# VectorE's order of formed weight operands and bank adds in the first FFN group

## The diff under test

At c = 1, kb = 1, that is in the last block of each of the two column blocks of the second half of D_FF, the last three formed operands are made before the adds of the first half's banks and the modulation of the next group's tile, and no longer behind them. The name in a few words ("makes all four, and then adds") means this order. Nothing else differs; the same instructions run on the same engines.

```diff
                 for d in range(2):
                     for kb in range(2):
                         dve_form_b(e, c, d, kb, 0)
+                        dve_form_b(e, c, d, kb, 1)
                         if c == 1 and kb == 1:
                             dve_add0(e, d, 1 - d)
                             dve_front2(e, 0, 2 + d, 4 * (1 - d) + 2)
-                        dve_form_b(e, c, d, kb, 1)
                         if c == 1 and kb == 0:
                             dve_front2_stats(e, 0, 2 + d)
```

## The computation

```python
u2 = (_layer_norm(x1) * (1.0 + scale2) + shift2).astype(dt)
h = jnp.square(jax.nn.relu(jnp.einsum('btd,df->btf', u2, w_ff1)))   # 2048 -> 8192
f = jnp.einsum('btf,fd->btd', h, w_ff2)                              # 8192 -> 2048
x2 = (_layer_norm(DEEPNORM_ALPHA * x1 + gate2 * f) * ln2_g + ln2_b).astype(dt)
```

## Baseline

| | |
|---|---|
| time, median of 3 runs | 3904.8 us |
| the profiled execution | 3905.5 us, its slowest core's span 3904.0 us |
| PE busy | 3585.7 us, 92% of the span |
| DVE busy | 1720.0 us, 44% |
| ACT busy | 1663.1 us, 43% |
| DMA, mean over the span | 218 GB/s in packets |
| mean granted TensorE clock, all cores | 0.970 to 0.975 |

### Profiler output for the unedited kernel

The page is one execution under the profiler, slowest core; times in us unless marked ns, Lnnn a source line. Parts: engine busy times, 40 slices in busy tenths (PEclk is TensorE's granted clock), DMA queues, the critical chain, the costliest instruction groups (busy, mean ns, idle before and its releaser), DMA issues.

```text
span 3904.0 us, 62472 instructions; the slowest of 8 cores (3866.2 to 3904.0 us)
## 1 busy us (share of the span) xinstructions
PE 3585.7 (92%) x21869; PEld 1931.8 (49%) x21869; DVE 1720.0 (44%) x2784; ACT 1663.1 (43%) x2761; POOL 558.8 (14%) x462
## 2 busy tenths in 40 slices
PE   3788999999998887999999989999999999999996
PEld 3334444333333332344444475757676666667663
DVE  4367766111232222268435373356335542555246
ACT  3246776888776665732112032232223231323120
POOL 0001110100000000056000133003200230023003
PEclk8889999999999998999999999999999999999998
DMA  9948887993999998756997779688877887788876
GB/s 179 198 94 150 171 159 125 167 150 71 138 155 142 146 136 118 140 213 238 295 281 259 259 257 323 243 280 301 307 264 261 292 305 266 269 313 284 288 251 234
DMA packets 253077, 851.36 MB, mean 218 GB/s; under 512 B 55992, under 2 KB 152728, under 8 KB 170984
## 3 DMA queue, kind: packets, MB, share of 16 engines
q1 hardware_dynamic: 145672, 649.00, 49.3%
q0 software_dynamic: 107104, 198.37, 32.0%
HBM read 875.74 MB, written 176.23 MB: 269 GB/s over the span
## 4 chain that ended last, share of the span: by engine, by line
PE 71%; DMA 9%; DVE 8%; ACT 6%; issue 4%; POOL 1%; another core or an unknown queue 0%; SPq 0%; DVEq 0%; ACTq 0%; POOLq 0%
PE ps L1093 20%; PE ps L1129 15%; PE ps L850 6%; PE ps L997 6%; PE ps L1023 5%; PE ps L899 5%; PE ps L866 5%; PE ps L745 2%; DVE big L1541 2%; PE ps L874 2%; DMA big<-wsc 2%; DMA big<-x1s 2%; ACT big L1363 2%; DMA big<-xs 1%; PE ps L731 1%
## 5 line engine op out<-in xcount | busy, mean ns | idle before, releaser
L1093 PE MATMUL ps<-big 128*128 128x256 bf16 x7168 | 787.7, 273 | 12.0 <-DMA big<-wsc 12.0
L1129 PE MATMUL ps<-big 128*128 128x512 bf16 x3584 | 787.6, 381 | 11.2 <-DMA big<-wsc 5.3
L1093 PEld LDWEIGHTS ps<-big 128*128 128x128 bf16 x7168 | 702.4, 98 | 98.1 <-issue 12.3
L1363 ACT ACTIVATE big<-ps,big 128x1024 bf16<-128x1024 f32 x584 | 631.1, 1113 | 187.7 <-PE ps L850 184.7
L1129 PEld LDWEIGHTS ps<-big 128*128 128x128 bf16 x3584 | 351.1, 98 | 436.5 <-issue 27.6
L850 PE MATMUL ps<-big 128*128 128x512 bf16 x1168 | 354.4, 385 | 59.6 <-ACT big L1363 57.8
L866 PE MATMUL ps<-big 128*128 128x512 bf16 x1168 | 352.3, 384 | 6.6 <-ACT big L1342 6.4
L745 PE MATMUL ps<-big 128*128 128x512 bf16 x1504 | 346.5, 385 | 0.2
L899 PE MATMUL ps<-big 128*128 128x512 bf16 x1280 | 311.6, 384 | 8.9 <-DVE big L1810 8.9
L2100 DVE TENSOR_TENSOR big<-ps,big 128x512 f32<-128x512 f32 x188 | 119.4, 685 | 442.8 <-PE ps L1129 395.5
L1023 PE MATMUL ps<-big 128*128 128x512 bf16 x1024 | 223.4, 381 | 7.5 <-DMA big<-wsc 7.5
(11 more groups left out here) (186 smaller groups left out, 3711.0 us busy)
## 6 DMA issues: line engine op xcount, KB each, us to landing
big<-wsc SPq DMA_DIRECT2D x256, 1024.0 KB, 8.2
big<-wts SPq DMA_DIRECT2D x192, 1024.0 KB, 7.4
wsc<-w_ff POOLq DMA_DIRECT2D x32, 2048.0 KB, 43.4
big<-xs SPq DMA_DIRECT2D x48, 1024.0 KB, 12.2
wts<-big SPq DMA_DIRECT2D x48, 1024.0 KB, 7.9
big<-x1s POOLq DMA_DIRECT2D x36, 1024.0 KB, 9.5
big<-w_mod POOLq DMA_DIRECT2D x32, 1024.0 KB, 23.6
x1s<-big SPq DMA_DIRECT2D x20, 1024.0 KB, 9.7
```

The source lines that it names most:

```text
L1093: x = e.matmul(o, lhsT=w[:, kc, j * 128:(j + 1) * 128], rhs=uq[U_SIDE[q]][:, kc, :], start=(q in ("P1", "P2", "P4", "P5") and j % 2 == 0 a ...
L1129: x = e.matmul(PSB[bank], lhsT=hq[H_SIDE[q]][:, 8 * kb + kc, t * 128:(t + 1) * 128], rhs=w[:, kc, :], start=(q in ("P1", "P2", "P5", "P4") ...
L1363: e.activation(out=PTe[i % 4], in_=ps2(2 * (i % 2)), func=AF.Exp, bias=ebias[:, 0:1], scale=ATT_SCALE).then_inc(s_ex, 1)
```

## On the chip

The kernel needs nearly the same time, 0.47% less.

| | before | after |
|---|---|---|
| time, undisturbed runs | 3901.2 to 3904.8 us (3 runs) | 3882.7 to 3890.8 us (5 runs) |
| median of these | 3903.9 us | 3885.7 us |
| ratio, 95% interval | | 0.9953 (0.9934 to 0.9971) |

The kernel became faster by 0.47%, some 18 us (3903.9 - 3885.7 = 18.2; the interval gives 11 to 26 us), and the interval lies wholly on that side. 3887 us was forecast, from 3904.8 us. Undisturbed runs are those in which neither half of the chip ran at a lower granted clock than the other; only such runs are compared.

A forecast was written before the change was run, and what follows sets the result against it. TensorE was taken to bound the kernel; 19.5 us of closed gaps less about 2 us of new waiting gave 17 to 18 us off its chain, so 3904.8 - 17.5 = 3887 us, range 3879 to 3897 us.

The forecast's parts named there:

- The load waits for the second form, which is behind the adds: Last block of each column block: the load into B12's buffer waits for the second form; VectorE idles 26.14 and 14.57 us.
- Both gaps close, 19.5 us: TensorE's two waits for a raw weight unit, 7.48 and 12.02 us, should both close with all forms ahead of the adds.
- The load is issued late, and lands 12.5 and 13.6 us later: Loads into B12's buffer, issued at 2191.72 and 2257.05, land when TensorE's gaps end, 12.5 and 13.6 us later.
- The adds stay where they are, since the fourth form ends some 8 us after B12 is used and the adds can't start for 14 us: On VectorE: buffer wait 5.3 us plus 2.3 us of form end before the adds can start, so adds and transposes stay.
- adds held behind the fourth form: Both blocks: buffer free late, adds some 13 us late, TensorE loses 26 us against 17.5 won, about 3913 us; no own chance.
- 1 to 3 us of new waiting before the third product behind the second gap: After the second gap VectorE must finish adds, four token sums and a formed unit before TensorE's third product: 1 to 3 us.

## Afterwards

### Why the forecast time was met, and which steps of the prediction failed

The forecast was 3887 us and the kernel took 3885.7 us. The mechanism was seen rightly: the second form of the block held back the load of a raw weight, and both gaps closed once it was moved. What failed is the sum that led to the time. It took 19.5 us for the gaps, about 2 us of new waiting behind them, and nothing for TensorE's slow clock behind a gap. On core 4, from which it was read, the stretch (defined below) shows 19.5 us of gaps, 4.3 us of new waiting and 2.7 us of clock, 17.9 us in all; over the eight cores it shows 15.6 us, 2.8 us and 2.4 us, 15.2 us in all. So the new waiting and the clock were mis-sized on that core, the gaps were too large for the other cores, and the errors cancel. Beside that, the step that priced the fourth form was too low, and the time that the load took was put down to the load alone. That the total came so near is in part luck: of the 18 us of the whole kernel the stretch explains 15.

**What caused the gain.** Before, TensorE stood still for a raw weight unit at the end of both column blocks, 5.8 us and 9.8 us as means of the eight cores, and it does not after the change. The load of that unit goes into the buffer of B12, the first weight unit of the block, and three things stood in front of it, in this order: VectorE's adds and its part of the next tile; the second form of the block, which was behind them in its program; and the two stores of 1 MB that SyncE issues right ahead of the load. Before, core 4, first block (the load itself follows at 2191.72):

```profile
2185.31 1.06 PE L663 MATMUL ps<-big 128*128 128x128 bf16 x16
...
2190.89 0.80 SPq L2644 DMA_DIRECT2D wts<-big  x2
```

The runs price them one by one, by the stretch from the first second matmul of group 0 to the first copy of product P6 in group 1 (mean of 8 cores):

| kernel | stretch, us | step |
|---|---|---|
| before | 371.5 | |
| second form early; its stores and the load still held until the adds and the tile are done | 366.1 | -5.4 |
| second form and stores early, load alone still held | 359.0 | -7.1 |
| second form, stores and load early | 359.3 | +0.3 |
| all four forms early: the change | 356.2 | -3.1 |

The steps add up to the 15.3 us of the change; each is the price in this order of undoing, from one profiled execution of each kernel, and not all on the same chip. The largest is the two stores ahead of the load. The lateness that is then left to the load, until the adds and the tile are done, costs nothing that these runs resolve: with it two cores still waited 3.1 and 3.4 us for a raw weight, but they then waited 2.8 and 2.3 us for VectorE's first formed unit of the next group, in place of 6.3 us. With the change in the first of the two blocks alone the stretch was 363.3 us, so each block brings its own part (8.2 and 7.1 us).

The time of the whole kernel moved by 18 us, the interval from 11 to 26 us. From the end of the stretch to the last second matmul the cores took 1583.5 us in place of 1587.8 us. Whether that 4 us is anything was not tested; the cores of the profile after differ there by 22 us among themselves.

**Point by point.**

*The load waits for the second form, which is behind the adds.* Right. With only that form moved, both gaps closed on all eight cores.

*Both gaps close, 19.5 us.* The mechanism was right, the size was that of the slowest core, where the gaps were 7.5 and 12.0 us. The mean was 15.6 us, and core 5 had 12.0 us. The load was issued 6.4 us behind the transposes in both blocks of all eight cores; what differs is how long it then took, 9.2 to 13.9 us until TensorE could start (mean 11.1 us), with 12.5 and 13.6 us on core 4.

*The load is issued late, and lands 12.5 and 13.6 us later.* The issue was late, but this landing was taken as what a load takes, and it was what a load takes behind two stores. With the second form early, the load held back until the adds and the tile were done (3.4 us behind the transposes) and the stores sent ahead of time, TensorE never had to wait for it past 8.3 us after the issue, on any core. With the stores held too, so that they went out 0.8 us ahead of the load, it was 9.2 to 13.1 us, with a mean of 10.8 us. The trace before had it: ahead of the burst of stores and loads the 16 DMA engines did nothing at all. Windows of core 4 (window, length, busy time and instructions of PE, PEld, DVE, ACT and POOL, granted clock, DMA share, GB/s):

```profile
2176.00:2190.80 14.80, 14.80 (x82) 7.22 (x81) 6.79 (x13) 2.90 (x8) 4.95 (x4) 1.00 0.00 1
2191.70:2204.20 12.50, 5.03 (x24) 2.07 (x23) 6.24 (x7) 0.00 (x0) 4.92 (x4) 0.85 1.00 296
```

The rows have 14.8 us with a share of 0.00, while the first formed operand lay ready and the second could have been made, then 12.5 us with a share of 1.00, and the gap at its end. The Trainium skill, "DMA: Bandwidth & Descriptors", section "Issuing engines are not separate DMA queues", says that transfers run on the same 16 DMA engines and interleave with each other. The traces fit this: the DMA share is 1.00 while stores and load are under way, and with two stores issued 0.8 us ahead the landing went from at most 8.3 us to a mean of 10.8 us. They do not tell interleaving from one transfer behind the other.

*The adds stay where they are, since the fourth form ends some 8 us after B12 is used and the adds can't start for 14 us.* Too optimistic. In the first block of the slowest core after the change it ended at 2172.93, 12.3 us after SyncE issued the stores at 2160.67; in the second it ended at 2230.96, 11.2 us after the stores at 2219.80, and the adds followed at once, just in time for the transposes. On one core the transposes waited 2.0 us for the adds of the first block. The estimate took 5.3 us from a store's issue to the next form, seen in a neighbouring block; here it was 10.0 us (2160.67 to 2170.64), with a DMA share of 1.01 in the window from 2160.7 to 2177. The rival that was told ahead of the result, adds held behind the fourth form, is real: with the load held back by hand and all forms ahead of the adds, each core waited 4.8 to 8.8 us for the adds, and the stretch was 364.0 us.

*1 to 3 us of new waiting before the third product behind the second gap.* This wait, for VectorE's first formed unit of the next group (the ring form), is 4.3 us on all cores. It was 1.8 us before as a mean, so 2.5 us are new; on core 4, from which the forecast read, there had been none. VectorE's chain sets it: last adds, four token sums, the formed unit. With the third and fourth form put back behind the first adds, and so into that chain, it was 6.3 us.

*Left out: the clock.* After both gaps on core 4 the granted clock was at half for some us, and this was in no term. Stretches of TensorE before, core 4 (window, length, busy time and matmuls, granted clock, DMA share, GB/s):

```profile
2196.74:2204.20 7.46, 0.00 (x0) 0.76 0.96 233
2204.21:2207.60 3.39, 3.39 (x9) 0.53 1.00 396
2207.60:2211.00 3.40, 3.40 (x18) 1.00 0.98 369
```

Nine matmuls in 3.39 us, and then 18 in 3.40 us: after 7.46 us of standing still the granted clock is 0.53, close to the level of 1.2 GHz, and then 1.00, that of 2.4 GHz. The Trainium skill, "TensorE: Matmul & The Clock Gate", section "What's actually happening", tells of two states, half and full rate, by how busy the array has been; the trace agrees. With the same matmuls, TensorE's busy time in the stretch fell from 353.8 to 351.4 us, so 2.4 us of the 15.3 are put down to this term (2.7 us on core 4).

So 19.5 - 2 was the sum forecast. As means, 15.6 (gaps) - 2.8 (2.5 for the ring form, 0.3 for the adds) + 2.4 (clock) = 15.2 is what the stretch shows, against 15.3 measured. On core 4 it is 19.5 - 4.3 + 2.7 = 17.9, and its stretch went from 373.3 to 355.4 us, which is 17.9 as well. The total was near because the gaps of the slowest core stood for all, and because the waiting taken too small and the clock left out nearly cancel.

### What to carry to other kernels

When a load into a reused buffer is late, follow everything that stands in front of its issue, and price what is issued right ahead of it as well: here two stores of 1 MB right ahead of the load cost more (7.1 us over two places) than the second form's place behind the adds did by itself (5.4 us), though only the form's early place lets the stores go early. An engine that idles ahead of a wait in its program, with ready work behind that wait, is the place to look: before the change VectorE of core 4 had stood for 26 us and the DMA engines for 15 us when the burst of stores and loads came. And take the size of a gap from all cores, not from the slowest alone, with the half-rate matmuls behind it (2.4 us here).

### What the runs showed of the hardware

- A load of 1 MB let TensorE start at most 8.3 us after its issue when the stores had gone out well ahead of it (second form and stores early, load held), and 9.2 to 13.1 us after it when two 1 MB stores were issued 0.8 us earlier (stores held too). From a store's issue to the form that needs its buffer it was 10.0 us with the DMA engines full (after the change, 2160.67 to 2170.64), and 4.0 us when they had been idle (before, 2190.89 to 2194.85).
- After a gap of TensorE of 4.2 us the granted clock read 0.50. After the change, core 2, the wait for the ring form and what follows (window, length, PE busy and matmuls, granted clock, DMA share, GB/s):

```profile
2248.60:2252.80 4.20, 0.00 (x1) 0.83 0.07 31
2252.89:2256.30 3.41, 3.41 (x17) 0.50 0.00 0
2256.30:2260.00 3.70, 3.70 (x27) 0.74 0.00 0
```

- VectorE's bf16 forms of 128x4096 took 3.08 and 3.10 us at 2184.33 and 2187.58, while GpSimd's multiplications ran (2182.76 to 2191.80), and 2.29 us at 2192.32, behind them. The four token sums take 2.01 to 2.28 us in group 1 with GpSimd busy beside them (2239.07 to 2250.39), and a median of 1.23 us over the four groups. The excess of the four sums and of the ring form (3.34 in place of 2.29 us) is 8.50 - 4.90 + 1.05 = 4.7 us, about the 4.3 us that TensorE still waits. All these are of core 2 after the change. That GpSimd's work is the cause was not tried, so this is a reading side by side and not a cause shown.
